# Gate and z blocks of the last piece inside its state-space chunks

**Profiler page.** One profiled execution on the slowest core, in us unless ns is written; L12 is line 12 of the kernel. 1 busy time (PEld: TensorE's weight loads), 2 busy tenths in 40 slices (PEclk: granted clock), 3 DMA queues, 4 the chain that ended last, 5 costly groups with the idle time before them and its releaser, 6 DMA issues.

```text
span 2320.7 us, 30868 instructions
## 1 busy us (share of the span) xinstructions
PE 1685.3 (73%) x10511; PEld 1161.4 (50%) x10511; DVE 1524.1 (66%) x4016; ACT 593.3 (26%) x1758; POOL 929.9 (40%) x840
## 2 busy tenths in 40 slices
PE   7899977686798889887999889996534433443444
PEld 7799977532686776665677667663100000000000
DVE  4534168877578536876656776535379778877865
ACT  4436155400145123445323341111011000010001
POOL 0000001155534553544454455566544544454442
PEclk9999999768899999998999999998656566666566
DMA  6487768399999999986899899998999999999996
GB/s 242 127 263 253 254 198 282 93 342 406 399 397 389 394 409 347 328 336 216 318 387 351 338 391 379 399 379 310 402 422 422 421 421 421 419 410 412 414 411 265
DMA packets 181932, 798.73 MB, mean 344 GB/s; under 512 B 20976, under 2 KB 21232, under 8 KB 147856
## 3 DMA queue, kind: packets, MB, share of 16 engines
q0 software_dynamic: 119808, 570.48, 62.6%
q1 hardware_dynamic: 59616, 219.33, 26.0%
q10 hardware_dynamic: 2352, 6.95, 1.0%
HBM read 779.81 MB, written 12.14 MB: 341 GB/s over the span
## 4 chain that ended last, share of the span: by engine, by line
PE 21%; DMA 15%; DVE 9%; issue 5%; POOL 3%; ACT 1%; another core or an unknown queue 1%; POOLq 0%; DVEq 0%; ACTq 0%
PE ps L493 10%; DMA s_wr<-in_uv,s_gidx 5%; PE ps L820 4%; DMA s_exr<-in_uv,s_gidx 3%; PE ps L803 2%; DMA s_scr<-in_uv,s_gidx 2%; PE ps L476 2%; DMA s_hT<-in_uv,s_gidx 2%; DVE s_exr L1759 1%; DMA s_xr<-in_uv,s_gidx 1%; DMA s_exr<-in_v,s_gidxT 1%; DVE s_wr L1759 1%; DMA s_hnr<-in_uv,s_gidx 1%; PE ps L562 1%
## 5 line engine op out<-in xcount | busy, mean ns | idle before, releaser
L493 PE MATMUL ps<-s_hnr,s_wr 128*128 128x256 f32 (+2 forms) x3968 | 677.8, 329 | 50.2 <-ACT s_hist_p L985 25.4
L493 PEld LDWEIGHTS ps<-s_hnr,s_wr 128*128 128x128 f32 x3968 | 606.4, 196 | 130.3 <-issue 79.8
L1361 POOL DMA_INDIRECT s_exr<-in_u,s_gidx x288 | 315.1, 1094 | 805.9 <-DVE s_act_z L1759 419.8
L1759 DVE CUSTOM_DVE_ANT_0 s_exr<-s_exr,s_tbg 128x1024 f32<-128x1024 f32 x407 | 491.1, 1221 | 182.9 <-DMA s_exr<-in_u,s_gidx 117.1
L1373 POOL DMA_INDIRECT s_exr<-in_v,s_gidxT x256 | 276.3, 1079 | 201.1 <-issue 80.5
L820 PE MATMUL ps<-s_exr,s_sw 128*32 128x512 f32 x476 | 158.0, 1050 | 168.9 <-DVE s_sw L1788 168.9
L1406 POOL DMA_INDIRECT s_exr<-in_uv,s_gidx x119 | 141.6, 1190 | 150.5 <-PE ps L820 122.0
L803 PE MATMUL ps<-s_exr,s_zb 128*32 128x512 f32 x1072 | 153.1, 659 | 34.7 <-DMA s_exr<-in_v,s_gidxT 24.8
L1181 ACT ACTIVATE s_gth<-s_g 128x4 f32<-128x4 f32 x64 | 13.2, 206 | 617.7 <-DVE s_g L1777 617.7
L1454 DVE SCALAR_TENSOR_TENSOR s_scr<-s_scr,s_par 128x128 f32<-128x128 f32 (+2 forms) x288 | 122.0, 426 | 48.5 <-ACT s_scr L991 40.6
L820 PEld LDWEIGHTS ps<-s_exr,s_sw 128*32 128x32 f32 x476 | 25.2, 159 | 249.0 <-DVE s_sw L1788 196.1
(11 more groups left out here) (321 smaller groups left out, 2678.3 us busy)
## 6 DMA issues: line engine op xcount, KB each, us to landing
s_wr<-in_wstream SPq DMA_DIRECT2D x360, 512.0 KB
s_tbg<-s_h2e ACTq DMA_DIRECT2D x36, 128.0 KB
s_exr<-in_u,s_gidx POOLq DMA_INDIRECT x288
s_exr<-in_v,s_gidxT POOLq DMA_INDIRECT x268
s_xr<-in_sample_h_in SPq DMA_DIRECT2D x8, 512.0 KB
s_scr<-in_sample_h_in SPq DMA_DIRECT2D x8, 512.0 KB
out_sample_h_out<-s_xr SPq DMA_DIRECT2D x8, 512.0 KB
out_sample_h_out<-s_scr SPq DMA_DIRECT2D x8, 512.0 KB
```

Of the source, the lines that this page charges most:

```text
L493: last = pe.matmul(ps[:, o % 2, 0:n], wring[:, slot, k, :], rhs[:, k, :], start=k == 0, stop=k == KT - 1)
L1361: pool.indirect_dma_start(uring[n % URING], None, a["u"], bass.IndirectOffsetOnAxis(ap=gidx[:, i % 2, s:s + 1], axis=0)).then_inc(u_in[n % ...
L1759: dve.tensor_tensor_reduce(out=u, in0=u, in1=tbg[:, i % 2, :], scale=1.0, scalar=0.0, op0=ALU.mult, op1=ALU.add, accum_out=act_z[:, i % 2, ...
```

**Timings so far.**

- time, median of three: 2299.59 us
- span of the profiled execution: 2320.7 us
- TensorE busy: 1685.3 us, 73%
- VectorE busy: 1524.1 us, 66%
- GpSimd busy: 929.9 us, 40%
- ScalarE busy: 593.3 us, 26%
- DMA, mean over the span: 344 GB/s, 798.73 MB
- last piece's chunks, then its gate and z blocks: 1016 to 1127, then 1127 to 1235 us
- last dense block's matmul starts: 1588.5 us

**Task.**

```python
h = rmsnorm(x, norm_mix)
proj = h @ w_in
rg_x, rg_gate, ssd_z, ssd_xbc, ssd_dt, merge = jnp.split(proj, IN_SPLITS, axis=-1)
rg_y, new_rg_h = rg_lru(rg_xc, ...)
y_a = (rg_y * jax.nn.gelu(rg_gate)) @ w_rg_out
xbc = jax.nn.silu(causal_conv(ssd_xbc, ...))
y, new_ssd_h = ssd_chunked(x, dt, A, B, C, ssd_h0)   # chunks of 128 tokens
y = (y + ssd_d * x) * jax.nn.silu(ssd_z)             # z: 2048 channels, 16 blocks of 128
y_b = rmsnorm(y, ssd_norm) @ w_ssd_out               # needs the row sums of y * y
g_a, g_b = jnp.split(merge, 2, axis=-1)              # g_b: 1024 channels, 8 blocks of 128
x = x + (jax.nn.sigmoid(g_a) * y_a + jax.nn.sigmoid(g_b) * y_b) @ w_out
x = x + peer(rmsnorm(x, norm_ffn), ...)              # top 128 of 16384 experts per token, rows gathered
```

**Modification.** In the last piece the eight gate blocks and the first twelve of the 16 z blocks are issued inside the two chunks. They accumulate in the bank of the totals and are read out of it by ScalarE. The silu of the twelve z blocks is formed as z(1 + tanh(z/2))/2 by ScalarE and VectorE; their squares are summed over blocks on VectorE into one tile, and one matmul adds that tile's row sums. Four z blocks stay behind the chunks as before. The slots of VectorE's flushes and of two final norms move, the last norm's gain is loaded later, and the plan of slots counts the blocks where they now stand. On ScalarE the decays of the next half step come before the next block.

```diff
@@ class Piece @@
-        self.early_gates = len(chunks) == 1
-        self.u0, self.o0, self.o1 = p * UNITS, p * OUTS, p * OUTS + (0 if self.early_gates else KT)
+        self.u0, self.o0 = p * UNITS, p * OUTS
         self.c_end = chunks[-1] + 1
+        self.fill = {c: [[] for _ in range(NG)] for c in chunks}
+        if len(chunks) == 2:
+            self.fill[chunks[0]] = [[("gb", g)] for g in range(NG)]
+            self.fill[chunks[1]] = [[("gb", NG + k) for k in range(4)]] + \
+                [[("z", 4 * g + k) for k in range(4)] for g in range(NG - 1)]
+        elif not samples:
+            self.fill[chunks[0]] = [[("gb", 2 * g), ("gb", 2 * g + 1)] for g in range(NG)]
+        self.ze = sum(kind == "z" for c in chunks for step in self.fill[c] for kind, _ in step)
+        self.o1 = self.o0 - self.ze
@@ dense_steps @@
-        gates = 2 * unit if pc.early_gates and not pc.samples else 0.0
-        out += [(("ssd", c, 0), 9.0)] + [(("ssd", c, g + 1), 7.0 + gates) for g in range(NG)]
+        out += [(("ssd", c, 0), 9.0)]
+        for g in range(NG):
+            fills = [(("fill", c, g, k), unit) for k in range(len(pc.fill[c][g]))]
+            out += fills[0:2] + [(("ssd", c, g + 1), 7.0)] + fills[2:]
     if pc.samples:
         out += [(("samp",), 22.0)] + [(("seq", b), 11.0 + unit) for b in range(DEC_B)]
-    out += [(("gb", b), unit) for b in range(0 if pc.early_gates else KT)] + [(("z", n), unit) for n in range(XB)]
+    out += [(("z", n), unit) for n in range(pc.ze, XB)]
@@ module @@
+NORM_SLOT = {i + (3 if GROUPS[i][0] == 0 else 2): tile for i, tile in LAST_OF.items() if i < WIDE}
+assert DUE[(len(PIECES) - 1, "z", XB - 1)] < SLOTS * min(NORM_SLOT) + 28
 assert all(DUE[(p, "wq", 9)] <= SLOTS * EDGE[p - 1] + EDGE_SLOT for p in (1, 2))
+
+
+def flush_slots():
+
+    order = [(pc.p,) + name for pc in PIECES for name, _ in dense_steps(pc)]
+    before_fill = {DUE[order[k - 1]] for k, name in enumerate(order) if name[1] == "fill" and name[0]}
+    out = {}
+    for i in range(2, WIDE):
+        for h, s in enumerate((6, 18)):
+            total = i * SLOTS + s
+            late = max(d for d in range(9) if not any(total < at <= total + d for at in before_fill))
+            out[i, s + late] = h
+    return out
+
+
+FLUSH = flush_slots()
@@ hybrid_layer @@
+        z_th, z_in = [nf[:, j * NMAX:(j + 1) * NMAX] for j in range(2)], [nf[:, (2 + j) * NMAX:(3 + j) * NMAX] for j in range(2)]
-            pc.M = pc.XBC[:, XB:XB + KT, :]
+            pc.M = [pc.XBC[:, XB + b, :] for b in range(KT)]
+            if last:
+                pc.M = [SCE[:, b * n:(b + 1) * n] for b in range(4)] + pc.M[0:4]
+        z_sum = wdt.rearrange("p k h -> p (k h)")
@@ sync @@
-            sp.dma_start(nf, a["nf"]).then_inc(ld_s, 16)
...
-                elif pc.early_gates:
-                    for u in range(pc.u0 + U_GB + RINGW, pc.u0 + U_Z + RINGW):
+                else:
+                    for u in range(pc.u0 + U_GB + RINGW, pc.u0 + U_Z + pc.ze + RINGW):
                         refill(u)
...
+                if last:
+                    sp.wait_ge(y_gated, XB * p + pc.ze)
+                    sp.dma_start(nf, a["nf"]).then_inc(ld_s, 16)
@@ tensor @@
+            def beside(pc, u):
+
+                slot = (pc.u0 + u) % RINGW
+                pe.wait_ge(w_full[slot], 16 * ((pc.u0 + u) // RINGW + 1))
+                pe.wait_ge(beside_kept, issued["beside"])
                 pe.wait_ge(flushed, issued["totals"])
                 for k in range(KT):
                     last = pe.matmul(ps[:, F_BANK, 0:pc.n], wring[:, slot, k, :], pc.HN[:, k, :],
                                      start=k == 0, stop=k == KT - 1)
                 last.then_inc(unit_done, 1)
+                issued["beside"] += 1
+
+            def gate_b(pc, b):
+                beside(pc, U_GB + b)
+
+            def early_z(pc, n):
+                beside(pc, U_Z + n)
...
+                def filler(g, k):
+                    if k < len(fill[g]):
+                        kind, i = fill[g][k]
+                        (gate_b if kind == "gb" else early_z)(pc, i)
+                        pace.after(pc, "fill", c, g, k)
 
...
                     if g + 1 < NG:
                         acum_rows(2 * g + 2)
-                    if gates:
-                        gate_b(pc, 2 * g)
+                    filler(g, 0)
                     intra(2 * g)
                     if g + 1 < NG:
                         acum_rows(2 * g + 3)
-                    if gates:
-                        gate_b(pc, 2 * g + 1)
+                    filler(g, 1)
                     intra(2 * g + 1)
                     if g + 1 < NG:
                         decay_sums(g + 1)
...
                     if g + 1 < NG:
                         inter(g + 1)
                     pace.after(pc, "ssd", c, g + 1)
+                    filler(g, 2)
+                    filler(g, 3)
...
                 pe.wait_ge(yg_sq, XB * pc.p + k + 1)
+                if pc.ze and k == pc.ze:
+                    pe.wait_ge(y_gated, XB * pc.p + pc.ze)
+                    stats(pc, z_sum[:, 0:pc.n], 0, XB)
                 last = stats(pc, pc.acc[:, k % 2, 0:pc.n], k, XB)
...
-                for b in range(0 if pc.early_gates else KT):
-                    unit(pc, U_GB + b, O_GB + b, pc.HN)
-                    pace.after(pc, "gb", b)
                 pe.wait_ge(intra_read, NG * pc.c_end)
                 if pc.samples:
                     pe.wait_ge(sm_y, 1)
-                for n in range(XB):
-                    unit(pc, U_Z + n, O_Z + n, pc.HN)
-                    if n >= 2:
+                for n in range(pc.ze, XB):
+                    unit(pc, U_Z + n, O_Z + n, pc.HNb)
+                    if n >= pc.ze + 2:
                         row_squares(pc, n - 2)
                     pace.after(pc, "z", n)
@@ scalar @@
-                act.activation(pc.M[:, b, :], ps[:, F_BANK, 0:pc.n], ACT.Tanh, scale=0.5).then_inc(gb_kept, 1)
+                act.activation(pc.M[b], ps[:, F_BANK, 0:pc.n], ACT.Tanh, scale=0.5).then_inc(beside_kept, 1)
+
+            def early_z(pc, n):
+
+                done(pc, U_Z + n)
+                if n >= 2:
+                    act.wait_ge(y_gated, XB * pc.p + n - 1)
+                act.activation(z_th[n % 2][:, 0:pc.n], ps[:, F_BANK, 0:pc.n], ACT.Tanh, scale=0.5)
+                act.activation(z_in[n % 2][:, 0:pc.n], ps[:, F_BANK, 0:pc.n], ACT.Copy).then_inc(beside_kept, 1)
+                if n:
+                    early_square(pc, n - 1)
+
+            def early_square(pc, n):
+                act.wait_ge(yg_ready, XB * pc.p + n + 1)
+                act.activation(z_in[n % 2][:, 0:pc.n], pc.XBC[:, n, :], ACT.Square).then_inc(yg_sq, 1)
 
             def ssd_chunk(pc, c, col):
-                first, gates = c == 0, pc.early_gates and not pc.samples
+                first, fill = c == 0, pc.fill[c]
+
+                def filler(g, k):
+                    if k < len(fill[g]):
+                        kind, i = fill[g][k]
+                        if kind == "z":
+                            early_z(pc, i)
+                        else:
+                            if first and g >= 2:
+                                act.wait_ge(inter_mm, c * NG + 2 * g - 3 + k)
+                            if pc.p == len(PIECES) - 1 and i in (0, 2):
+                                act.wait_ge(idx_ready, 2 * (FIRST[1] + 1 + i // 2))
+                            gate_b(pc, i)
+                        pace.after(pc, "fill", c, g, k)
...
                 for g in range(NG):
-                    decays(2 * g + 1)
-                    if gates:
-                        if g >= 2:
-                            act.wait_ge(inter_mm, c * NG + 2 * g - 3)
-                        gate_b(pc, 2 * g)
-                    if not gates:
+                    if g == 0:
+                        decays(1)
+                    filler(g, 0)
+                    if not first:
                         scaled_by_head(g)
                     act.wait_ge(pair_mm, c * NG + (g + 1))
                     act.wait_ge(inter_read, c * NG + g)
                     act.activation(eas, ps[:, 4, :], ACT.Exp).then_inc(eas_ready, 1)
                     if g + 1 < NG:
                         decays(2 * g + 2)
-                    if gates:
-                        if g >= 2:
-                            act.wait_ge(inter_mm, c * NG + 2 * g - 2)
-                        gate_b(pc, 2 * g + 1)
+                    filler(g, 1)
+                    if g + 1 < NG:
+                        decays(2 * g + 3)
                     pace.after(pc, "ssd", c, g + 1)
+                    filler(g, 2)
+                    filler(g, 3)
+                if pc.ze and c == pc.chunks[-1]:
+                    early_square(pc, pc.ze - 1)
@@ vector @@
+            def early_product(pc, n):
+
+                j = n % 2
+                th, zin = z_th[j][:, 0:pc.n], z_in[j][:, 0:pc.n]
+                dve.wait_ge(beside_kept, KT * len(PIECES) + n + 1)
```

(114 more changed lines are left out.)

**Forecast.** The last piece's dense work was taken to hold the wide phase's start, TensorE setting its pace only in part. Of about 37 us to be had, 15 stay idle and 22 are gained: 2278 us, between 2263 and 2298.

**Effect.** The kernel now needs 1.9% more time.

The changed kernel took 2344.07 us (median of five, 2340.46 to 2347.85) against 2299.59 us before (2295.47 to 2300.53 over five). The ratio is 1.0194 with a 95% interval of 1.0173 to 1.0214, so some 44.6 us (0.0194 x 2299.59) were lost where 22 had been forecast as gained.

The account below looks back on a forecast made before the run.

Parts of the forecast that it names:

- 22 had been forecast as gained: Last piece's chunks and gate and z blocks: 22 us gained, of at most about 37 us, with 15 us left idle.
- I leave 15 us of idle time: TensorE in the last piece's stretch: 15 us of idle time stays, so not all of the 37 us comes.
- the small steps at a chunk's opening: Each state-space chunk opens with a string of small steps that no block covers; part of why idle time remains.
- the one bank: All moved blocks share one bank, so each waits until ScalarE has read the one before; no separate size given.
- about 6 us for eleven row-square matmuls: Twelve of 16 z-block row-square matmuls become one; eleven fewer save TensorE about 6 us.
- 30 us of idle time: Inside the two state-space chunks, 1016 to 1127 us, TensorE was read as idle for 29.4 us.
- the 37 us counted: Most to be had: the 219 us stretch against about 182 us of TensorE busy time without the saved row squares.
- The strongest way to slower: ScalarE's z reading waits for VectorE's norm: 3 us at 12 blocks, 36 us, about 2314 us; slower overall 0.16.
- VectorE had room: VectorE pays two more passes per z block, some 10 us, but has over 70 us free in the stretch.
- DMA did not bound the stretch: DMA moves the stretch's 67.6 MB in 197 us at 343 GB/s, below the 394 it reached.
- what the dense work gains or loses does reach the end: The last piece's dense work holds the start of the otherwise unchanged wide gather phase, so the gain should reach it.

**Why the prediction was wrong.**

The forecast was 2278 us, 22 us faster; the time was 2344 us, 44.6 us slower (1.0194 of before). The stretch below runs from the first matmul of the last piece's first state-space chunk to the first matmul of its output projection.

**The step that failed: "I leave 15 us of idle time".** This is what was to be left of TensorE's idle time once the blocks stood in the chunks, counted from the small steps at a chunk's opening and the one bank. TensorE idled 55.7 us of the stretch's 241.9; the kernel before, profiled again in an execution of ordinary length, idled 24.1 of 199.3. The forecast took TensorE's idle time as a store into which blocks could be put, and did not ask in which order the other engines read them. ScalarE's program had the reading of each step's first block ahead of the scaling of the old state and the next decays. So ScalarE idled until the block was done and then worked for 4 to 5 us while TensorE waited for the decays: 28.1 us in eight waits, against 9.0 in the kernel before. This is the main cause of the loss. When that reading alone was put behind the decays, those waits fell to 2.2 us, the stretch from 241.9 to 197.5 us, and the kernel from 2344 to 2303.8 us, 1.0031 of before in place of 1.0194. With all blocks put back behind the chunks, the z blocks formed as before, and the rest of the change kept (later load, moved norms and flushes, earlier decays), it took 2297.0 us, 1.0007 of before; so that rest costs nothing measurable.

The forecast named the one bank only for ScalarE's reading of the block before. It left out that VectorE must also flush a total out of that bank first: 13.4 us in three waits. With the flush made earlier, and ScalarE's order left as it was, the waits fell to 7.7 us and the kernel took 2334.3 us, 1.0171 of before, an interval of 1.0134 to 1.0208 that overlaps that of the change: a smaller cause at most.

**The busy time was mis-sized too.** The forecast took off about 6 us for eleven row-square matmuls, so in the stretch as cut here, where its trace has 184.1 us busy, about 178 us of TensorE work were expected. Measured were 186.2, at a granted clock of 0.90 where the kernel before had 0.97 in an execution of ordinary length. Against that execution, TensorE's idle time explains 31.6 us of the stretch's growth of 42.6 and busy time 11.0. With ScalarE's order mended the busy time was 174.7 us, at a clock of 0.96.

**The base was too large.** The forecast read 30 us of idle time and a stretch of 219 us from an execution 21 us above the timed median; in the stretch as cut here that is 28.9 of 213.0 us. A second trace of the same kernel showed 24.1 of 199.3 us. So the most to be had was smaller than the 37 us counted. The row squares did leave TensorE: 28 matmul records of 8.3 us before, six of 1.8 us with both ScalarE's order and the flush mended. But in that run the 24 blocks' own matmuls took 91.1 us against 86.6, and TensorE was busy 174.6 us against 175.2, so the saving did not shorten its work.

**The strongest way to slower was named wrongly.** It was to be ScalarE's reading of z waiting for VectorE's norm two blocks earlier, at 3 us for each of twelve blocks. That wait was 5.5 us in total, in two instances (ScalarE's work and line, releaser; us in total, times, longest):

```profile
ACT s_nf L1060 <- DVE s_xr L1591: 5.5, 2, 4.0
```

The right engine was named, but what ScalarE waited for was TensorE's own block, and TensorE paid for it behind four gate blocks (16.0 us) and only two z blocks (10.0 us).

**What held.** VectorE had room, with 139.7 us busy of 241.9. DMA did not bound the stretch, busy for 0.72 of it. And what the dense work gains or loses does reach the end: the wide phase took 729.0 us after the change and 731.8 before it.

**Where the gain went.** Even with ScalarE's order and one flush wait mended the kernel took 2297.7 us, 1.0011 of before (0.9986 to 1.0035). Its stretch was 194.3 us, 5 us shorter. The blocks had cleared 14 us of waits for the decays and for VectorE's weights, and brought back 10 of waits for the flush and the bank. Whether the 5 us left are lost again between the output projection and the end of the dense work is open: that part took 353.4 us in this trace, 351.3 with all blocks behind the chunks, and 343.4 and 355.1 in the two traces of before, so single traces scatter by more than the difference.

The Trainium skill, "Perfetto Trace Analysis", section "Optimization Strategy", says that interleaving regimes whose most-contended engines differ may improve the time. No run here shows a gain from it: the interleaving lost 44.6 us with ScalarE's reading of the filler ahead of the work that TensorE waits for, 7.1 with it behind, and with the flush mended too there was no measurable difference.

**What to carry to other kernels.**

Filling one engine's idle time with other work puts a read of that work into another engine's program. Put that read behind everything that the first engine waits for next, not where the filler was issued: here this one line's place was worth 37 of 45 us. Before forecasting from idle time, walk one step of every engine in program order, and see that the profiled execution is as long as the timed ones: the forecast's own trace was 21 us too long.

**What the runs showed of the hardware.**

Idle time cost twice. Two stretches of the changed kernel, just before and during the first moved block (start and end, length, busy time of TensorE, its weight loads, VectorE, ScalarE and GpSimd, each with its instructions; granted clock, DMA share, GB/s):

```profile
1029.40:1036.15 6.75, 1.08 (x10) 0.92 (x9) 6.48 (x18) 0.40 (x1) 1.17 (x1) 0.95 0.15 62
1036.15:1042.85 6.70, 6.70 (x20) 5.13 (x24) 2.33 (x4) 0.00 (x0) 4.49 (x4) 0.55 0.77 237
```

After 6.75 us in which TensorE was busy for 1.08, the block ran at a granted clock of 0.55 of 2.4 GHz, near the 1.2 GHz level, and took 6.70 us. Blocks in the same chunk that followed other matmuls, at a clock of 1.00, took 3.62. So a wait of 5.67 us for a flush cost 3 us more behind it. The waits for the decays did the same: after one of 4.44 us TensorE's next 4.76 us ran at a clock of 0.50, and the eight matmuls of the decay rows took 2.07 us where the eight before the wait had taken 1.06.
